# Five x buffers in the halo, an interleaved first own sub, gate decays inside gate and up, and a later cast of w_down in a hybrid decoder layer

## The chip, the cores and the metric

The program runs on the 8 NeuronCores of one Trainium2 chip, as eight independent programs with different data. Each core has TensorE (PE, matmuls into PSUM), VectorE (DVE), ScalarE (ACT, table functions), GpSimd (POOL) and SyncE (SP, here only a queue of DMAs); each runs its own instruction stream in order, and the streams meet by semaphores alone. DMAs are issued from SP's and POOL's streams. The metric is the device time in microseconds of the slowest core.

## What is computed

One decoder layer on 4 prompts of 8192 tokens (D = 1024) and on 32 short samples. Cut to what matters:

```python
xn = rmsnorm(x, norm_mix)
u, gate, q, k, v = project_in(xn, w_in)          # one matmul, 1024 -> 2560
uc = causal_depthwise_conv(u, w=4)               # width-4 convolution
r, i = sigmoid(block_diag(uc, w_a)), sigmoid(block_diag(uc, w_x))
a = exp(-8 * r * softplus(-lam))
h_t = a_t * h_{t-1} + sqrt(1 - a_t**2) * (i_t * uc_t)   # a scan over the tokens
y_lru = h * gelu(gate)
y_att = dilated sliding-window attention, three (window, dilation) patterns, weighted by denominators
x = x + concat(rmsnorm(y_lru), rmsnorm(y_att)) @ w_out
x = x + (silu(xn2 @ w_gate) * (xn2 @ w_up)) @ w_down     # xn2 = rmsnorm(x)
y = rmsnorm(x)
```

## The kernel before

Each core owns 4096 tokens of a prompt, in 8 subs of 512 tokens (n = 8 to 15), and a sample sub of 16 tokens (n = 16). Ahead of them come 8 halo subs (n = 0 to 7): the 4096 tokens before the own ones, of which only the recurrent state (u, convolution, gates, scan) and, from n = 4, keys and values are needed.

**Halo sub n.** The x of a sub comes in 4 blocks of 128 tokens, 512 KB each (`sp_x`, line 432). ACT squares a block and sums it (`act_sq_x`, lines 974 to 986), POOL turns the sum into a scale (`pool_x`, 1600 to 1608), DVE multiplies (`dve_xnb`, 1247), PE transposes (`pe_T`, 608), DVE copies the result to `xnT` (1255). PE projects (`pe_groups`, 651 and 659). Then per channel chunk c of four: DVE convolves (`dve_conv`, 1311 and 1314), ACT converts to bf16 (`act_ucb`, 1037), PE multiplies by the two gate matrices (`pe_gate`, 683 and 684), ACT takes two tanh (`act_tanh`, 1046 and 1048), the decay, an exponential and a square (`act_decay`, 1055 and 1061), and at the end of the sub the root (`act_root`, 1067); DVE multiplies (`dve_w`, 1326) and scans (`dve_scan`, 1342 to 1349). The order of each engine is written out by hand (`act_halo`, `dve_halo`, `pe_halo`). All x blocks go through two buffers `xa`, block b in buffer b % 2, so that blocks 2 and 3 of a sub load only after blocks 0 and 1 were normalized. On ACT the square of block 2 of the next sub stands before the tanh of chunk 0, that of block 3 before the tanh of chunk 2.

**Weights, on POOL, in the same time.** A list `PIECES` (line 35) of 72 pieces of 128 rows is loaded, cast with a gain by POOL (`pool_piece`, 1660 and 1668) and, for w_gate and w_up, written to scratch in HBM as bf16 (1670); the 24 first (`NP1`) are w_in and w_out, which stay in SBUF (`wres`, `w_out_bf`). Per halo sub POOL does four parts of 3 pieces (2 from n = 4), with the scales of x between the parts and three copies of w_down with a cast from HBM to HBM in part 3 (line 1779). In sub 5 SP stores the 20 tiles of w_in to scratch (`wi_s`, 562).

**Sub 8.** First all 20 groups of its projections, then convolution and gates chunk by chunk (`act_GU(7)`, `dve_GU(7)`: the first half of the gate and up routine without its matmuls), with the squares of sub 9 between them, then decays, roots and attention 8 (`pe_DB(7)` and so on).

**Steady state, n = 8 to 15.** Three stages: AC, the output projection of n with the projections of n + 1; GU, gate and up of n, 22 steps f of 16 matmuls (820), with silu on ACT (1158) and the product on DVE (1463), in two pairs of PSUM banks in turn, and convolution and gates of n + 1 and x of n + 2 between them; DB, down of n (844) between the 28 units of attention n + 1. A unit is scores (PE, 703 and 708), an exponential (ACT, 1195), a mask (DVE, 1488 to 1494), values (PE, 729 and 733). Twelve down steps of four matmuls stand ahead of the second unit's scores. The decays and roots of n + 1 stand on ACT at the head of DB (`act_DB`, 1176), between three loads of function tables. After attention POOL squares its results (1731, 1739) for the norm of the two groups (`pe_ssq`, 746), which the output projection needs. A ring of 8 weight tiles of 256 KB (`ring`) is filled by SP.

## Time and profile before

| what | value |
|---|---|
| median of 3 runs | 2488.07 us (2486.24 to 2492.13) |
| profiled execution | 2485.36 us, its slowest core's span 2483.8 us |
| spans of the 8 cores | 2468.0 to 2483.8 us |
| PE, DVE, ACT, POOL busy | 79%, 48%, 39%, 20% of the span |
| halo subs 0 to 7 | about 61 to 438 us |
| sub 8 until its first exponential | 438 to 520 us |
| attention 8 | 520 to 589 us |
| steady state, a sub | about 220 to 230 us |

The rows below are of the slowest core, core 2. A busy share is of an engine's own instructions, without issue and semaphores; a wait is put down to the releaser that came last. Stages are cut by hand from the timeline: a halo sub begins with DVE's scan of the sub before.

### The profile page before, as it was taken

The page shows a single profiled execution, that of the slowest core. Times are in us where ns is not written, and L with a number is a line of the kernel's source. Part 1 is how long each engine was busy: PE and PEld are TensorE (multiplying, and loading weights), DVE is VectorE, ACT ScalarE, POOL GpSimd, SP SyncE. Part 2 cuts the span into 40 slices and gives each one's busy share as a digit, 9 for nine tenths or more (in the row PEclk, how much of TensorE's full clock was granted, in tenths as well). Part 3 has the DMA queues.
Part 4 walks back from the last instruction along what each step waited for, and adds up shares of the span by engine and source line. Part 5 has one row for each costly group of instructions (what it writes and reads, how often), then busy time and mean ns, then how long its engine had stood idle before and what let it go on. Part 6 is the DMA issues. An engine that isn't in the chain of part 4 may idle for free.

```text
span 2483.8 us, 39400 instructions; the slowest of 8 cores (2468.0 to 2483.8 us)
## 1 busy us (share of the span) xinstructions
PE 1952.4 (79%) x12734; PEld 964.5 (39%) x12734; DVE 1183.4 (48%) x1823; ACT 978.8 (39%) x1471; POOL 499.0 (20%) x731
## 2 busy tenths in 40 slices
PE   0423746648998998999899889989988997698754
PEld 0111322324444444444444444444444444344432
DVE  1686757544434545543454555355444535622221
ACT  1555547354345235434523542443345235322120
POOL 3577754011000101100120111011101101211200
PEclk9755878857999999999999999999999999898766
DMA  6678894121552562455256335524642552465536
GB/s 129 180 221 234 231 251 136 43 86 52 182 145 77 182 184 81 137 187 144 82 170 212 86 124 195 174 56 142 231 122 94 190 164 64 151 212 167 174 101 216
DMA packets 173295, 373.18 MB, mean 150 GB/s; under 512 B 29382, under 2 KB 35398, under 8 KB 173098
## 3 DMA queue, kind: packets, MB, share of 16 engines
q1 hardware_dynamic: 142666, 282.96, 37.3%
q0 software_dynamic: 30432, 87.71, 12.3%
q8 instruction: 110, 1.80, 0.3%
q14 instruction: 87, 0.71, 0.1%
HBM read 324.79 MB, written 57.32 MB: 154 GB/s over the span
## 4 chain that ended last, share of the span: by engine, by line
PE 59%; ACT 11%; DVE 10%; issue 8%; DMA 6%; SPq 3%; POOL 2%; ACTq 0%; DVEq 0%; POOLq 0%
PE psum L820 24%; PE psum L844 9%; PE psum L659 8%; PE psum L770 5%; ACT mem_g L1195 4%; PE psum L651 4%; PE psum L733 3%; DMA mem_x<-xs 2%; DVE mem_w L1314 2%; PE psum L708 2%; DVE mem_g L1491 1%; DMA wg_s<-mem_r 1%; ACT mem_t L1055 1%; DMA mem_r<-wu_s 1%; DVE mem_g L1376 1%
## 5 line engine op out<-in xcount | busy, mean ns | idle before, releaser
L820 PE MATMUL psum<-mem_g,mem_r 128*128 128x512 bf16 (+1 forms) x3168 | 633.9, 356 | 21.5 <-DMA mem_r<-wg_s 11.0
L820 PEld LDWEIGHTS psum<-mem_g,mem_r 128*128 128x128 bf16 x3168 | 287.3, 99 | 349.8 <-issue 24.6
L844 PE MATMUL psum<-mem_r,mem_g 128*128 128x512 bf16 (+1 forms) x1452 | 370.3, 399 | 12.3 <-DVE xnT L1255 9.3
L1195 ACT ACTIVATE mem_g<-psum 128x1024 bf16<-128x1024 f32 x224 | 229.1, 1023 | 277.2 <-PE psum L708 213.9
L1463 DVE TENSOR_TENSOR mem_g<-mem_q,psum 128x512 bf16<-128x512 f32 (+1 forms) x198 | 124.6, 629 | 425.4 <-PE psum L820 424.2
L1158 ACT ACTIVATE mem_q<-psum 128x512 f32<-128x512 f32 (+1 forms) x198 | 109.1, 551 | 459.9 <-PE psum L820 433.8
L659 PE MATMUL psum<-xnT,mem_r 128*128 128x512 bf16 (+1 forms) x1024 | 207.8, 355 | 11.4 <-DVE mem_q L1268 10.7
L844 PEld LDWEIGHTS psum<-mem_r,mem_g 128*128 128x128 bf16 (+1 forms) x1452 | 139.1, 102 | 159.7 <-issue 43.1
L683 PE MATMUL psum<-mem_u,Wa_bd 128*128 128x512 bf16 x64 | 28.5, 446 | 172.4 <-ACT mem_u L1037 145.1
L733 PE MATMUL psum<-mem_g,mem_kv 128*128 128x128 bf16 x1280 | 110.7, 237 | 60.3 <-DVE mem_g L1491 38.0
L1491 DVE TENSOR_TENSOR mem_g<-mem_g,mxa 128x1024 bf16<-128x1024 bf16 x128 | 97.7, 769 | 123.2 <-ACT mem_g L1195 123.2
L1731 POOL TENSOR_TENSOR mem_x<-mem_q 128x512 bf16<-128x512 bf16 (+1 forms) x36 | 40.5, 1126 | 527.5 <-DVE mem_q L1353 437.4
L659 PE MATMUL psum<-xnT,mem_g 128*128 128x512 bf16 x512 | 129.3, 416 | 15.2 <-DVE xnT L1255 8.4
L770 PE MATMUL psum<-w_out_bf,mem_q 128*128 128x512 bf16 (+1 forms) x528 | 132.7, 409 | 5.0 <-DVE mem_g L1376 4.0
L659 PEld LDWEIGHTS psum<-xnT,mem_r 128*128 128x128 bf16 x1024 | 91.1, 98 | 111.0 <-issue 14.1
L1314 DVE SCALAR_TENSOR_TENSOR mem_w<-u_main,cw,mem_w 128x512 f32<-128x512 f32 x144 | 119.6, 831 | 15.5 <-DVE mem_w L1311 0.5
L1606 POOL TENSOR_SCALAR rstd_x<-ssq_x 128x1 f32<-128x1 f32 (+1 forms) x65 | 19.8, 305 | 501.5 <-ACT mem_x L986 499.9
L608 PE MATMUL psum<-ident_b,mem_x 128*128 128x128 bf16 (+1 forms) x520 | 49.0, 253 | 90.4 <-DVE mem_x L1247 75.0
L733 PEld LDWEIGHTS psum<-mem_g,mem_kv 128*128 128x128 bf16 x1280 | 83.9, 106 | 83.6 <-issue 82.3
L1739 POOL TENSOR_TENSOR mem_x<-mem_q 128x512 bf16<-128x512 bf16 (+1 forms) x36 | 37.5, 1045 | 361.5 <-DVE mem_q L1481 317.4
L1019 ACT ACTIVATE mem_kv<-psum 128x512 bf16<-128x512 f32 x48 | 28.6, 595 | 182.8 <-PE psum L651 182.8
L1344 DVE TENSOR_TENSOR_SCAN mem_w<-mem_t,hstate,mem_w 128x512 f32<-128x512 f32 x64 | 89.2, 1394 | 7.4 <-DVE mem_w L1342 0.9
(189 smaller groups left out, 2631.1 us busy)
## 6 DMA issues: line engine op xcount, KB each, us to landing
mem_r<-wg_s SPq DMA_DIRECT2D x198, 256.0 KB, 4.0
mem_r<-wu_s SPq DMA_DIRECT2D x198, 256.0 KB, 3.8
mem_r<-wd_s SPq DMA_DIRECT2D x198, 256.0 KB, 2.7
mem_r<-wi_s SPq DMA_DIRECT2D x160, 256.0 KB, 3.4
mem_x<-xs SPq DMA_DIRECT2D x46, 512.0 KB, 4.4
mem_g<-xs SPq DMA_DIRECT2D x32, 512.0 KB, 5.1
o_y<-mem_g SPq DMA_DIRECT2D x32, 512.0 KB, 3.3
mem_q<-xs SPq DMA_DIRECT2D x18, 512.0 KB, 6.0
```

Source lines behind the costliest of these rows:

```text
L651: m = pe.matmul(bank(pb)[0:m_rows, :].rearrange("p (c d) -> p c d", c=4), lhsT=xnT[:, kc, rows], rhs=w[:, k0:k0 + 4, kc, :], start=(kc == ...
L659: m = pe.matmul(bank(pb)[:, 0:NT], lhsT=w[:, k0, kc, :], rhs=xnT[:, kc, 0:NT], start=(kc == 0), stop=(kc == 7))
L733: m = pe.matmul(ob[:, r * 128:(r + 1) * 128], lhsT=Vr[:, (n - 4 + kb) % 5, r * VR + hs:r * VR + hs + 128], rhs=ex, start=False, stop=(u == ...
L770: m = pe.matmul(bank(P(n) + 2 * h + z)[0:bs, :], lhsT=y[:, c, ts], rhs=w_out_bf[:, 4 * z + c, h * 512:(h + 1) * 512], start=(c == 0), stop ...
L820: m = pe.matmul(bank(b0 + (w == "u"))[:, 0:NT], lhsT=ring[:, slot_of(n, k), kc, :], rhs=xn2T[:, kc, 0:NT], start=(kc == 0), stop=(kc == 7))
L844: m = pe.matmul(bank(Q(n) + blk)[0:bs, :], lhsT=hmid[:, f, blk * bs:(blk + 1) * bs], rhs=wd[:, (f % 2) * 512:(f % 2 + 1) * 512], start=(f ...
L1158: act.activation(out=sg[f % 2][:, 0:NT], in_=bank(P(n) + 2 * (f % 2))[:, 0:NT], func=AF.Silu).then_inc(*act_ffn.on(n, "sg", f))
L1195: act.activation(out=E[g % 3], in_=bank(P(n), 2), func=AF.Exp, scale=0.125).then_inc(*act_att.on(m, "exp", g))
L1314: dve.scalar_tensor_tensor(out=uv, in0=taps[j], scalar=cw[:, c, j:j + 1], in1=uv, op0=ALU.mult, op1=ALU.add).then_inc(*dve_gates.on(n, *(( ...
L1344: dve.tensor_tensor_scan(out=h, data0=thr[:, c, :], data1=h, initial=hstate[:, c:c + 1], op0=ALU.mult, op1=ALU.add).then_inc(*dve_gates.on ...
L1463: dve.tensor_tensor(out=hmid[:, f, 0:NT], in0=sg[f % 2][:, 0:NT], in1=bank(b0 + 1)[:, 0:NT], op=ALU.mult).then_inc(*dve_ffn.on(n, "h", f))
L1491: m = dve.tensor_tensor(out=e2, in0=e2, in1=mxa[:, :].unsqueeze(1).to_broadcast([128, 2, 512]), op=ALU.mult)
```

## The change

1. `xa` gets five buffers: one in `mem_x` as before, and four in the room of `w_out_bf` (`mem_o`), used by subs 0 to 9, one per block. SP loads block b of sub n + 1 when block b of sub n is normalized. The squares of these subs write to two buffers of their own (`xsq`) instead of `xnb`, and on ACT they stand behind tanh and decay of chunk 0 and behind the eviction of the first v.
2. w_out's pieces go to the end of the list (64 pieces before them, `NP2`), each part of a halo sub takes 2 pieces, and w_out is cast once the last x block of sub 9 has been normalized. All 22 copies of w_down are issued by POOL after that.
3. Sub 8: `act_first`, `dve_first` and a new order on PE put convolution and gates between the projections; the squares of sub 9 stand between the gates; two of its four blocks are transposed ahead of attention 8, two in its units 1 and 2.
4. In GU the decays of n + 1 follow silu f = 11 and the roots silu f = 16, each between two table loads, and from f = 12 three pairs of banks are used in turn. `act_DB` keeps one table load.

```diff
-PIECES = [("kv", kc) for kc in range(8)] + [("gq", kc) for kc in range(8)] + [("wo", kc) for kc in range(8)]
+PIECES = [("kv", kc) for kc in range(8)] + [("gq", kc) for kc in range(8)]
 PIECES += [(w, kc, t) for t in range(3) for w in "gu" for kc in range(8)]
-NP1 = 24
+PIECES += [("wo", kc) for kc in range(8)]
+NP1 = 16
+NP2 = 64
...
-        xa = [view(mem_x, 0, [128, D]), view(mem_q, 8256, [128, D])]
+        xa = [view(mem_x, 0, [128, D])] + [view(mem_o, 4096 * i, [128, D]) for i in range(4)]
+        xsq = [view(mem_q, 8256 + 2048 * i, [128, D], BF16) for i in range(2)]
...
         def xslot(n, blk):
-            return blk % 2 if n <= 8 else 0
+            return 1 + blk if n <= 9 else 0
...
-            if n <= 8:
-                if blk >= 2:
-                    sp.wait_ge(*dve_norm.at(n, "xnb", blk - 2))
-                elif n > 0:
-                    sp.wait_ge(*dve_norm.at(n - 1, "xnb", blk + 2))
+            if n <= 9:
+                if n > 0:
+                    sp.wait_ge(*dve_norm.at(n - 1, "xnb", blk))
...
+        def ffn_bank(n, f):
+
+            return (P(n), P(n) + 2)[f % 2] if f < 12 else (P(n), P(n) + 2, Q(n))[f % 3]
...
-            pe_groups(pe, 8, 0, 99)
             for c in range(4):
+                pe_groups(pe, 8, 3 * c + 3 if c else 0, 3 * c + 6)
                 pe_gate(pe, 8, c)
-            for blk in range(4):
-                pe_T(pe, 9, blk)
+            pe_groups(pe, 8, 15, 20)
+            pe_T(pe, 9, 0)
+            pe_T(pe, 9, 1)
             pe_DB(pe, 7)
...
             out_of(("k", 0), ("k", 1))
-            act_sq_x(act, n + 1, 2)
             act_tanh(act, n, 0)
             act_decay(act, n, 0)
+            act_sq_x(act, n + 1, 2)
...
+        def act_first(act):
+
+            act_groups(act, 8, [("u", c) for c in range(4)])
+            act_ucb(act, 8, 0)
+            act_groups(act, 8, [("g", 0), ("g", 1)])
+            act_tanh(act, 8, 0)
+            act_ucb(act, 8, 1)
+            act_groups(act, 8, [("g", 2), ("g", 3)])
+            act_tanh(act, 8, 1)
+            act_ucb(act, 8, 2)
+            act_sq_x(act, 9, 2)
+            act_tanh(act, 8, 2)
+            act_ucb(act, 8, 3)
+            act_sq_x(act, 9, 3)
+            act_tanh(act, 8, 3)
+            act.preload_act_table_set("exp_and_others")
+            for c in range(4):
+                act_decay(act, 8, c)
+            act_groups(act, 8, [("v", blk) for blk in range(4)])
+            act.preload_act_table_set("sqrt_and_others")
+            for c in range(4):
+                act_root(act, 8, c)
...
+                if f == 11 and n + 1 <= SMP:
+                    act.preload_act_table_set("exp_and_others")
+                    for c in range(4):
+                        act_decay(act, n + 1, c)
+                    act.preload_act_table_set("silu_and_others")
+                if f == 16 and n + 1 <= SMP:
+                    act.preload_act_table_set("sqrt_and_others")
+                    for c in range(4):
+                        act_root(act, n + 1, c)
+                    act.preload_act_table_set("silu_and_others")
...
-            act.preload_act_table_set("natural_log_exp_and_others")
-            for c in range(4):
-                act_decay(act, m, c)
-            act.preload_act_table_set("sqrt_and_others")
-            for c in range(4):
-                act_root(act, m, c)
             act.preload_act_table_set("natural_log_exp_and_others")
...
+        def dve_first(dve):
+            for c in range(4):
+                dve_scan(dve, 7, c)
+                dve_conv(dve, 8, c)
+                if c == 1:
+                    dve_groups(dve, 8, [("q", 0)])
+                    dve_w(dve, 8, 0)
+                    dve_xnb(dve, 9, 0)
+                if c == 2:
+                    dve_groups(dve, 8, [("q", 1), ("q", 2)])
+                    dve_w(dve, 8, 1)
+                    dve_xnb(dve, 9, 1)
+            dve_carry(dve, 8)
+            dve_groups(dve, 8, [("q", 3), ("k", 0)])
+            dve_w(dve, 8, 2)
+            dve_groups(dve, 8, [("k", 1), ("k", 2)])
+            dve_w(dve, 8, 3)
+            dve_groups(dve, 8, [("k", 3)] + [("v", blk) for blk in range(4)])
+            for blk in range(2):
+                dve_xnT(dve, 9, blk)
+                dve_xnb(dve, 9, blk + 2)
...
-                        for f in range(3 * n, min(3 * n + 3, NFF)):
-                            pool.dma_start(out=wd_s[:, f // 2, :, f % 2, :].rearrange("h p n -> p h n"),
-                                           in_=w_down[f * 128:(f + 1) * 128, :].rearrange("p (h n) -> p h n", h=2)).then_inc(*wd_out.on(f))
...
-                    for _ in range(3 if n < 4 else 2):
+                    for _ in range(2):
                         pool_piece(pool, i)
                         i += 1
+            pool_x(pool, 9, 2)
+            pool_x(pool, 9, 3)
             pool_stores(pool, 8)
             while i < len(PIECES):
                 pool_piece(pool, i)
                 i += 1
-            pool_GU(pool, 7)
+            for f in range(NFF):
+                pool.dma_start(out=wd_s[:, f // 2, :, f % 2, :].rearrange("h p n -> p h n"),
+                               in_=w_down[f * 128:(f + 1) * 128, :].rearrange("p (h n) -> p h n", h=2)).then_inc(*wd_out.on(f))
```

## Rows read from the trace of the kernel before

**Rows 1.** Stages: length, busy time per engine, granted clock, DMA share, GB/s.
```profile
core 2: us, PE busy (x) PEld busy (x) DVE busy (x) ACT busy (x) POOL busy (x), PEclk, DMA share, GB/s
189.60:241.70 52.10, 15.45 (x72) 6.95 (x72) 36.58 (x42) 25.89 (x42) 37.20 (x47) 0.60 0.86 226
291.50:334.20 42.70, 30.71 (x139) 13.15 (x138) 34.64 (x45) 28.39 (x47) 31.92 (x42) 0.86 0.78 214
334.20:399.30 65.10, 30.39 (x138) 13.12 (x137) 32.06 (x45) 28.40 (x47) 28.48 (x38) 0.76 0.83 228
...
438.30:470.00 31.70, 30.36 (x142) 13.65 (x140) 16.77 (x27) 8.24 (x13) 0.49 (x1) 1.00 0.00 1
470.00:520.30 50.30, 11.77 (x64) 5.43 (x61) 20.04 (x31) 26.65 (x39) 5.30 (x12) 0.56 0.43 140
520.30:588.90 68.60, 44.24 (x441) 31.92 (x442) 35.37 (x47) 33.77 (x38) 9.50 (x7) 0.50 0.01 2
...
641.70:719.50 77.80, 77.80 (x385) 36.25 (x384) 31.87 (x49) 25.22 (x43) 4.31 (x10) 1.00 0.64 198
```

**Rows 2.** Waits of DVE, ACT, POOL, 61 to 440 us: total, times, longest.
```profile
DVE mem_w L1326 <- ACT psum L1048: 45.6, 11, 23.5
...
DVE mem_x L1247 <- POOL rstd_x L1608: 8.1, 4, 2.6
...
ACT mem_x L986 <- DMA mem_x<-xs: 66.7, 8, 24.9
...
POOL mem_r L1668 <- DMA wg_s<-mem_r: 14.5, 5, 8.5
```

**Rows 3.** Timeline of POOL: start, duration, instruction; w_down copies, two casts.
```profile
97.49 2.07 POOL L1779 DMA_DIRECT2D wd_s<-w_down  x3
...
265.13 1.34 POOL L1668 TENSOR_SCALAR mem_r<-mem_r,g_ffn 128x1024 bf16<-128x1024 f32 x1
...
268.57 1.12 POOL L1668 TENSOR_SCALAR mem_r<-mem_r,g_ffn 128x1024 bf16<-128x1024 f32 x1
```

**Rows 4.** DMA issues, 60 to 440 us: size, median us to landing.
```profile
wd_s<-w_down POOLq DMA_DIRECT2D x22, 256.0 KB, 10.2
wi_s<-mem_g SPq DMA_DIRECT2D x20, 256.0 KB, 18.2
```

**Rows 5.** Convolution steps: ns (min, median, max) in the span; mean in the halo.
```profile
L1314 DVE SCALAR_TENSOR_TENSOR mem_w<-u_main,cw,mem_w x144: 750/752/2310, 67.1 to 1997.8; 128x512 f32<-128x512 f32 x144
...
L1314 DVE SCALAR_TENSOR_TENSOR mem_w<-u_main,cw,mem_w 128x512 f32<-128x512 f32 x48 | 47.5, 989 | 5.1
```

**Rows 6.** Timeline of sub 8: start, duration, instruction, idle time before it.
```profile
442.05 24.33 PE L659 MATMUL psum<-xnT,mem_g 128*128 128x512 bf16 x112 [1.34 <-ACT u_main L1004]
...
476.39 0.58 PE L683 MATMUL psum<-mem_u,Wa_bd 128*128 128x512 bf16 x1 [3.10 <-ACT mem_u L1037]
...
506.66 1.06 ACT L986 ACTIVATE mem_x<-mem_x 128x1024 bf16<-128x1024 f32 x1 [7.53 <-DMA mem_x<-xs]
...
509.97 1.01 PE L608 MATMUL psum<-ident_b,mem_x 128*128 128x128 bf16 x8 [7.37 <-DVE mem_x L1247]
...
520.34 1.02 ACT L1195 ACTIVATE mem_g<-psum 128x1024 bf16<-128x1024 f32 x1
```

**Rows 7.** Timeline of ACT after gate and up of sub 8.
```profile
721.51 0.81 ACT L1055 ACTIVATE mem_t<-mem_t,cvec 128x512 f32<-128x512 f32 x1
...
727.56 1.28 ACT L1183 ACT_TABLE_LOAD   x1
728.86 2.56 ACT L1067 ACTIVATE u_main<-u_main,quarter_t 128x512 f32<-128x512 f32 x4
```

**Rows 8.** Timeline of PE there: second scores, first values, and their waits.
```profile
733.89 0.40 PE L703 MATMUL psum<-mem_q,mem_kv 64*128 64x128 bf16 x8 [0.21 <-ACT mem_g L1195]
...
734.95 0.61 PE L729 MATMUL psum<-mem_g,mem_kv 128*128 128x128 bf16 x8 [0.65 <-DVE mem_g L1488]
```

**Rows 9.** Timeline of PE in the sample's stage: second transposes of the cache.
```profile
2271.69 1.09 PE L897 MATMUL psum<-ident_f,mem_kv 128*128 128x128 f32 x4 [3.21 <-ACT mem_kv L1205]
```

More of the change, by code:

```diff
@@ L546, in sync_program @@
             sp_x(sp, 0, 3)
[L547 to L548 removed]
+            for blk in range(4):
+                sp_x(sp, 1, blk)
             for n in range(8):
[L550 to L554 removed]
+                for blk in range(4):
+                    sp_x(sp, n + 2, blk)
                 if n >= 5:
@@ L878, in pe_DB @@
             for g in range(NU):
+                if n == 7 and g in (1, 2):
+                    pe_T(pe, 9, g + 1)
                 if n >= 8:
@@ L1104, in act_halo @@
                 act.preload_act_table_set("gelu_apprx_tanh_and_others")
-                act_groups(act, 8, [g for g in groups(8) if evac_by_act(8, g[0])])
+                act_sq_x(act, 9, 0)
+                act_sq_x(act, 9, 1)
+        def act_first(act):
[19 more added lines that the diff above has]
+                act_root(act, 8, c)
         def act_out_y(act, n, blk):
@@ L1231, in scalar_program @@
                 act_halo(act, n)
[L1232 removed]
+            act_first(act)
             act_DB(act, 7)
@@ L1513, in dve_DB @@
                 dve_mask(dve, m, g)
+                if n == 7 and g in (1, 2):
+                    dve_xnT(dve, 9, g + 1)
                 if g in (2, 4, 9):
@@ L1580, in vector_program @@
                 dve_halo(dve, n)
-            for c in range(4):
-                dve_scan(dve, 7, c)
-            dve_groups(dve, 8, groups(8))
-            dve_GU(dve, 7)
+            dve_first(dve)
             dve_DB(dve, 7)
@@ L1642, in pool_load @@
                     pool.wait_ge(*act_setup.at("u", 7))
+                if i >= NP2:
+                    pool.dma_start(out=cv_f[i % 3], in_=w_out[rows, :]).then_inc(*cvf_in[i % 3].on(i))
+                    return
                 c0, cn = 1024 * p[2], (768 if p[2] == 2 else 1024)
```

109 lines of the change are left out of this document (56 added, 53 removed).

## The prediction

> **What bounds the kernel now.** I read the table of stages first: it gives each stage its busy engines and its granted clock. In a whole gate and up stage TensorE (PE) is busy for all of 77.8 us [rows 1]; there nothing can be won, only lost. In the first half no engine is full. Of the eight halo subs, counted from 0, sub 5 takes 42.7 us, sub 3 52.1 and sub 6 65.1, while VectorE (DVE) is busy for 32 to 37 us in each of these and PE for 15 to 31 [rows 1]. So a halo sub is DVE's work plus DVE's waits. The table of waits says which: between 61 and 440 us DVE waits 45.6 us for ScalarE (ACT) to finish the gate tanh, and 8.1 us for the x scale from GpSimd (POOL) [rows 2]. Neither is ACT's or POOL's own work. ACT had waited 66.7 us for x blocks from DMA [rows 2], because with two x buffers the square of block 2 is queued ahead of the tanh and its load can only start once block 0 is normalized. The longest single wait for the tanh, 23.5 us, lies in sub 6, behind the store of the input tiles. Sub 5 has neither wait: 42.7 us is what the cycle costs when x is early.
>
> Between the halo and attention 8 lie 82 us (438.3 to 520.3). After the projections PE is busy for 11.8 of 50.3 us [rows 1]: convolution, gates and the four x blocks of sub 9 run there one after another, each x block waiting for its own load, the last one 7.53 us, PE after it 7.37 us [rows 6]. Then come decays, roots and three table loads before the first exponential at 520.34 [rows 6].
>
> In the steady half the same decays and roots follow the last silu: a table load, decays from 721.51, a table load of 1.28 us, roots to 731.4, a table load, then the exponential [rows 7]. But PE has twelve down steps to do meanwhile and waits at the end only 0.21 us for the exponential and 0.65 us for the mask [rows 8].
>
> **Part 1, four x buffers in the halo.** Removed: the waits of [rows 2], 45.6 + 8.1 = 53.7 us, since the squares now sit behind tanh and decay of chunk 0 and their x was loaded a sub earlier. What is late next? DVE itself, and POOL, which still serves the scales between weight pieces. A piece costs POOL 3.44 us from cast to cast [rows 3]; four pieces lie ahead of the scale of block 2, 13.8 us, and by the DVE timeline that scale is due some 15 us after the previous one: cover of about 1 us, gone whenever a piece waits for its store (8.5 us at worst [rows 2]). I take 1 us back in each of five subs, 5 us. The store of the 20 input tiles to scratch (18.2 us to landing [rows 4]) stays at the head of sub 6. It hits the next x loads no more (they are a sub ahead), but still POOL's pieces: 8 us back. The last halo sub gets pieces that it had not: 1 us back. Start: the third and fourth block are still issued behind SyncE's constants, so only 1 us is won.
>
> Weight traffic: w_down's 22 copies and w_out's loads leave the halo, and three pieces per part become two. Eight pieces (by their shapes 512 KB in, 256 KB out) and four x blocks of 512 KB are 8.4 MB a sub; sub 3 moved 226 GB/s [rows 1], at which 8.4 MB need 37 us, so bandwidth does not set a 42 us cycle. Fewer casts also disturb DVE less: one convolution step takes 752 ns at the median of the whole run but 989 ns on average in the halo [rows 5]. With a ninth of the casts gone I take 4 us (0 to 12). A row and a rule meet here. The Trainium skill (SBUF — State Buffer, "SBUF: two separate sides") says that VectorE and GpSimd take a shared port pair as an exclusive lock and that the loser fully blocks; the spread of 750 to 2310 ns in [rows 5] agrees. By it eight casts fewer at 1.1 us would give up to 9 us in place of 4.
> Part 1: 53.7 − 5 − 8 − 1 + 1 + 4 = 45 us; bounds 20 (POOL takes back 5 us a sub) and 65 (nothing taken back, 12 us from calmer DVE).
>
> **Part 2, sub 8.** 112 matmuls of the projection take 24.33 us [rows 6], 1.74 us per group of 8, so 20 groups are 34.8 us. Among them now stand the gates (8 matmuls of 0.58 us at the lower clock, 5 us), and the evictions: q and k are evicted by DVE, which does convolutions of about 3.3 us in between, with two psum banks. Laying the two orders beside each other I find stalls of 4 us at the first u (ACT squares two x blocks first), 1 at the second gate, 3 and 5 at q3 and k1, 4 at the third v, behind four decays of ACT (1.5 us from one to the next, [rows 7]). That is 57 us from 438.3, with table loads and roots (1.28 + 2.56 + 1.28, [rows 7]) 58 to 62 until the first exponential, which runs partly beside the last groups: 496, where it was 520.3. Gain 24 us; without the stalls it would be 32, with all of DVE's convolutions in series 10. Against it: blocks 2 and 3 of sub 9 are transposed inside attention 8, 1.01 us of PE each [rows 6], with two DVE copies; and POOL's eight w_out casts fall on its masks. I charge 6 us for both (0 to 10). w_down's 22 copies are issued behind them, 22 × 0.69 = 15 us of POOL (three take 2.07 us [rows 3]), ahead of the squares of attention 8; they end some 35 us before attention does, so they cost nothing unless issue blocks (rival below). New waits: POOL's first w_out cast waits for the last normalized x block of sub 9, and behind it on POOL stand only the w_out casts, those copies and the squares. SyncE is moved past nothing that is due: it waits for the last w_out cast and then loads ring tiles needed some 45 us later. Part 2: 18 us; bounds 4 and 30.
>
> **Part 3, decays and roots inside gate and up.** ACT is busy for 25.2 of 77.8 us there [rows 1]. At f = 11 it gets 1.28 + 4 × 1.5 + 1.28 = 8.6 us at a stretch, at f = 16 1.28 + 2.56 + 1.28 = 5.1 us. PE takes 77.8 / 22 = 3.5 us a step, and with the third bank pair it needs the silu of step 12 only after the up half of 11 and all of 12 to 14, 12 us after the gate half of 11. ACT, with 0.6 us for each silu, is back after 0.6 + 8.6 + 0.6 = 9.8. Cover 2 us; were it gone, each stall of PE would count 8 times. Queued behind the burst on ACT are silu 12 and 13 and the square of the third x block, which still comes a step before DVE asks for it. Won: the two waits of [rows 8], 0.86 us, and six repeats of them of 0.87 to 2.6 us, 8 us together; and in the stage of the sample PE's wait of 3.21 us [rows 9]. Part 3: 11 us; bounds 0 and 15. The rule against it: the Trainium skill (ScalarE: Activation LUTs, "Table sets: the hidden batching unit") wants all calls of one table set done before switching, and the change switches seven times a sub where five were enough. By it the part loses 2 × 1.28 × 8 = 20 us in place of winning 11. The row of ACT's busy share says the loads fall in idle time.
>
> **Sum.** 45 + 18 + 11 = 74 us off the profiled 2485.4 gives 2411; the median shown is 2.7 us above the profiled execution, so 2414 us. I shade this by 4 us, as all three parts rest on covers of 1 to 2 us: 2418.
>
> **Rivals.** (a) POOL paces the halo: the scales come late in every sub because pieces wait for their stores; for it, [rows 2] (POOL waits of up to 8.5 us), against it sub 5 with 42.7 us under full traffic. Halo gain 20 to 25: 2440 us. (b) DVE, less disturbed and without waits, shortens its cycle below 42 us, to the 35 us of busy time plus 4: 3 us more in six subs, and sub 8 without stalls: 2392 us. (c) Slower: POOL's issue of the 22 w_down copies blocks until earlier ones land. They land in 10.2 us [rows 4]; one at a time they are 224 us, the squares of sub 8 behind them come some 180 us late and its output projection with them: 2418 + 180 = 2598. It turns to slower than before once more than 70 us are added to the 35 us of cover, that is if each copy holds POOL for over 5 us. Against it, three in a row issued in 2.07 us while each took 10 [rows 3, 4]. (d) ACT's table loads are on the path after all: 2418 + 31 = 2449. (e) The change does not do what it says: x arrives no earlier since DMA is the limit; 52 us cycles stay, only parts 2 and 3 count: 2460.
>
> **How the numbers follow.** Forecast 0.50, (a) 0.18, (b) 0.17, (c) 0.04, (d) 0.05, (e) 0.06. The forecast's own range is 2400 to 2435. The range 2388 to 2458 leaves out (c), (e) and a third of (b). About 0.2%, 5 us, is what a measurement can tell from no change; faster 0.94, within 0.02, slower 0.04.
>
> **What would show it.** The halo's DVE waits for the tanh near zero, and cycles of 40 to 44 us; the projection of sub 8 starting near 395 us; the first exponential of attention 8 some 58 us after it; PE without gaps at f = 12 to 18, and no wait of the second score group. I am wrong if POOL rows stand where x loads stood, if PE waits for silu at f = 15, or if the squares of sub 8 come after its attention.

## The result, and the profile after

| what | before | after |
|---|---|---|
| median | 2490.1 us (2486.24 to 2493.88, 4 runs) | 2417.85 us (2414.33 to 2419.17, 4 runs) |
| profiled execution, its slowest span | 2485.36, 2483.8 us | 2418.6, 2417.1 us |
| PE, DVE, ACT, POOL busy | 79%, 48%, 39%, 20% | 80%, 49%, 41%, 21% |

After over before is 0.971, with a 95% interval of 0.9692 to 0.9728: faster, by 72 us. Line numbers moved with the edits: PE's L654 in after is L659 of before, ACT's L1237 is L1195, DVE's L1372 is L1326, POOL's L1863 is L1779.

The stages of after, core 2, the same view as [rows 1]: sub 3, sub 5, sub 6; then from the first scan of sub 7 to the first exponential, from there to the last exponential of attention 8, and gate and up of sub 8.

```profile
core 2: us, PE busy (x) PEld busy (x) DVE busy (x) ACT busy (x) POOL busy (x), PEclk, DMA share, GB/s
180.96:224.80 43.84, 15.63 (x71) 7.04 (x71) 35.43 (x41) 24.56 (x38) 26.93 (x33) 0.61 0.64 192
269.52:312.38 42.86, 28.69 (x133) 12.54 (x136) 35.83 (x46) 28.40 (x47) 29.12 (x37) 0.88 0.76 235
312.38:356.38 44.00, 30.96 (x134) 13.51 (x136) 32.92 (x46) 28.39 (x47) 25.27 (x37) 0.81 0.96 307
393.58:456.74 63.16, 43.19 (x188) 18.19 (x188) 36.10 (x53) 32.81 (x51) 13.80 (x20) 0.90 0.23 73
456.74:534.07 77.33, 44.89 (x457) 33.03 (x459) 43.59 (x50) 33.83 (x38) 36.83 (x41) 0.52 0.94 154
590.60:668.40 77.80, 75.84 (x370) 35.36 (x376) 33.22 (x52) 37.49 (x58) 3.50 (x8) 1.00 0.64 198
```

Every halo sub now costs what sub 5 cost before: 52.1 and 65.1 us became 43.8 and 44.0, and sub 5 itself stayed at 42.9 (42.7). Attention 8 got longer, not shorter: 77.3 us for 68.6, with POOL busy for 36.8 us of it instead of 9.5 and DVE for 43.6 instead of 35.4. Gate and up is as long as before, 75.74 us from the first silu of sub 8 to its last in both kernels (each of cores 0 to 3), although ACT is now busy for 37.5 us of the stretch shown instead of 25.2.

The waits of the halo in after, 61 to 400 us (total, times, longest), answer to [rows 2].

```profile
ACT mem_u L1051 <- DVE mem_w L1360: 52.4, 25, 4.6
POOL mem_r L1739 <- DMA wu_s<-mem_r: 10.2, 3, 7.5
DVE mem_w L1372 <- ACT psum L1062: 7.3, 7, 1.8
DVE mem_x L1293 <- POOL rstd_x L1675: 4.3, 3, 2.6
```

DVE's wait for the tanh fell from 45.6 to 7.3 us, that for the scale from 8.1 to 4.3. ACT's 66.7 us of waiting for x are gone; what ACT waits for now is DVE's convolution.

The timeline of core 2 after (start, duration, instruction, idle time before it), in five places: sub 8 and its first exponential, attention 8, gate and up of sub 8, the head of its down stage, and the sample. It answers to [rows 6 to 9].

```profile
394.39 3.04 PE L654 MATMUL psum<-xnT,mem_g 128*128 128x512 bf16 x11
399.38 7.07 PE L654 MATMUL psum<-xnT,mem_g 128*128 128x512 bf16 x32 [1.95 <-ACT u_main L1018]
...
414.28 0.38 PE L680 MATMUL psum<-mem_u,Wa_bd 128*128 128x512 bf16 x1 [1.54 <-DVE mem_w L1372]
...
421.14 1.89 PE L654 MATMUL psum<-xnT,mem_g 128*128 128x512 bf16 x8 [2.81 <-DVE mem_q L1316]
...
429.50 5.30 PE L654 MATMUL psum<-xnT,mem_g 128*128 128x512 bf16 x16 [4.31 <-DVE mem_q L1316]
...
444.38 6.38 PE L646 MATMUL psum<-mem_g,xnT 128*128 128x512 bf16 x16 [3.97 <-ACT mem_kv L1033]
451.58 1.28 ACT L1141 ACT_TABLE_LOAD   x1
...
454.70 1.95 DVE L1390 TENSOR_TENSOR_SCAN mem_w<-mem_t,hstate,mem_w 128x512 f32<-128x512 f32 x1
456.74 1.02 ACT L1237 ACTIVATE mem_g<-psum 128x1024 bf16<-128x1024 f32 x1
...
472.24 14.81 POOL L1863 DMA_DIRECT2D wd_s<-w_down  x22
487.07 5.91 POOL L1802 TENSOR_TENSOR mem_x<-mem_q 128x512 bf16<-128x512 bf16 x4
491.05 4.08 DVE L1559 TENSOR_TENSOR mem_g<-mem_g,mxa 128x1024 bf16<-128x1024 bf16 x2
494.68 1.01 PE L729 MATMUL psum<-mem_g,mem_kv 128*128 128x128 bf16 x8 [6.95 <-DVE mem_g L1559]
...
630.03 1.28 ACT L1205 ACT_TABLE_LOAD   x1
631.32 0.81 ACT L1069 ACTIVATE mem_t<-mem_t,cvec 128x512 f32<-128x512 f32 x1
634.73 13.98 PE L825 MATMUL psum<-mem_g,mem_r 128*128 128x512 bf16 x63
...
679.30 0.40 PE L699 MATMUL psum<-mem_q,mem_kv 64*128 64x128 bf16 x8
679.63 0.62 PE L725 MATMUL psum<-mem_g,mem_kv 128*128 128x128 bf16 x8
...
2204.55 0.63 PE L907 MATMUL psum<-ident_f,mem_kv 128*128 128x128 f32 x4 [0.84 <-ACT mem_kv L1247]
```

Sub 8's projection starts at 394 us; the five waits above are 14.6 us together, and the first exponential comes at 456.74. In attention 8 the copies of w_down hold POOL for 14.8 us, the four squares that had queued behind them run back to back, and two masks of DVE that overlap them take 4.08 us, where the pair took 2.12 us in the kernel before; PE then waits 6.95 us. The pair before:

```profile
548.90 2.12 DVE L1491 TENSOR_TENSOR mem_g<-mem_g,mxa 128x1024 bf16<-128x1024 bf16 x2
```

In gate and up PE runs 63 matmuls without a break beside the decays. The second scores and the first values have no wait left, for 0.21 and 0.65 in [rows 8]; the sample's waits, 3.21 us at most [rows 9], are 0.84 to 1.2 here.

For the comparison of runs I cut each trace into six stages: halo (first instruction to the first scan of sub 7), sub 8 (to the first exponential of attention 8), attention 8 (to its 28th exponential), the stretch to the first exponential of attention 9, the six subs up to that of attention 15, and the rest. The table is the mean of cores 0 to 3. On the chip of the first four experiments cores 4 to 7 ran some 15 to 42 us behind cores 0 to 3 whatever the kernel, the one before too; so all runs are compared on cores 0 to 3. Each row is one execution. Where runs share a stage's code, its means agree within 2 us in the halo (392.5 to 394.4 in after, e3, e4, e7 and e8) and within 0.5 us in attention 8 (74.0 to 74.4 in after, e1, e3, e6, e8 and e10); whole spans of one kernel differ by some 4 us between executions (after: 2407.3 to 2411.0).

| run | halo | sub 8 | attention 8 | to 9 | six subs | rest | span |
|---|---|---|---|---|---|---|---|
| before | 436.1 | 80.9 | 65.5 | 146.7 | 1326.3 | 421.6 | 2477.0 |
| after | 392.6 | 62.4 | 74.0 | 141.3 | 1316.7 | 424.0 | 2411.0 |
| e1 two buffers | 405.0 | 61.7 | 74.4 | 140.9 | 1316.4 | 423.9 | 2422.3 |
| e2 w_down in the halo | 399.3 | 61.3 | 70.1 | 140.8 | 1317.9 | 423.5 | 2412.9 |
| e3 decays behind | 394.4 | 62.5 | 74.4 | 147.3 | 1328.5 | 426.0 | 2433.2 |
| e4 sub 8 in series | 392.5 | 70.0 | 73.7 | 141.3 | 1318.2 | 423.9 | 2419.7 |
| e5 three pieces | 396.3 | 62.7 | 75.0 | 141.0 | 1316.9 | 424.5 | 2416.3 |
| e6 squares first | 389.6 | 60.9 | 74.3 | 141.0 | 1314.9 | 426.0 | 2406.8 |
| e7 casts on ACT | 393.2 | 62.7 | 74.7 | 140.8 | 1315.9 | 423.4 | 2410.7 |
| e8 lead 6 | 392.6 | 61.7 | 74.4 | 141.4 | 1315.0 | 423.7 | 2408.8 |
| e9 three gains | 388.7 | 60.2 | 68.6 | 148.5 | 1315.3 | 421.1 | 2402.4 |
| e10 two buffers, squares first | 414.0 | 61.2 | 74.3 | 140.9 | 1317.4 | 423.6 | 2431.5 |
| e11 old halo | 437.1 | 60.2 | 70.0 | 141.3 | 1316.5 | 423.0 | 2448.1 |
| e12 casts denser | 388.4 | 60.9 | 68.9 | 141.8 | 1317.1 | 424.0 | 2401.1 |

So of 66.0 us, the halo gave 43.5, sub 8 and its attention 18.5 − 8.5 = 10.0, the rest 12.5.

### The profile page after: what moved, and what is told of

Its sections match the earlier page's. It is cut to its first block, busy times and chain, and to the rows that moved or that the text cites. A ratio compares the mean times of both kernels' runs of the same rounds, so it can differ in the third digit from the quotient of the medians.

```text
span 2417.1 us, 39323 instructions; the slowest of 8 cores (2405.0 to 2417.1 us)
## 1 busy us (share of the span) xinstructions
PE 1925.1 (80%) x12526; PEld 958.3 (40%) x12734; DVE 1189.7 (49%) x1823; ACT 996.0 (41%) x1486; POOL 500.3 (21%) x731
## 4 chain that ended last, share of the span: by engine, by line
PE 63%; DVE 14%; ACT 8%; issue 8%; DMA 3%; SPq 2%; POOL 1%; DVEq 0%; ACTq 0%; POOLq 0%
PE psum L825 25%; PE psum L852 12%; PE psum L654 8%; PE psum L766 4%; PE psum L646 4%; ACT mem_g L1237 3%; DVE mem_w L1360 3%; PE psum L729 3%; DVE mem_w L1390 2%; PE psum L704 2%; DVE mem_g L1559 2%; DVE mem_g L1444 1%; PE psum L907 1%; PE psum L725 1%; DMA mem_r<-wu_s 1%
## 5 line engine op out<-in xcount | busy, mean ns | idle before, releaser
L825 PE MATMUL psum<-mem_g,mem_r 128*128 128x512 bf16 (+1 forms) x3104 | 627.4, 356 | 25.1 <-DMA mem_r<-wu_s 10.8
L1237 ACT ACTIVATE mem_g<-psum 128x1024 bf16<-128x1024 f32 x224 | 229.2, 1023 | 353.6 <-PE psum L704 211.8
L852 PE MATMUL psum<-mem_r,mem_g 128*128 128x512 bf16 (+1 forms) x1365 | 350.1, 396 | 20.5 <-DVE xnT L1301 9.3
L654 PE MATMUL psum<-xnT,mem_r 128*128 128x512 bf16 (+1 forms) x995 | 205.6, 355 | 13.3 <-DVE mem_q L1314 10.8
L852 PEld LDWEIGHTS psum<-mem_r,mem_g 128*128 128x128 bf16 (+1 forms) x1452 | 138.1, 101 | 160.0 <-issue 43.5
L654 PE MATMUL psum<-xnT,mem_g 128*128 128x512 bf16 x500 | 130.7, 422 | 24.2 <-DVE xnT L1301 9.8
L654 PEld LDWEIGHTS psum<-xnT,mem_r 128*128 128x128 bf16 x1024 | 91.2, 99 | 111.7 <-issue 15.2
L766 PE MATMUL psum<-mem_o,mem_q 128*128 128x512 bf16 (+1 forms) x518 | 126.9, 401 | 7.4 <-DVE mem_g L1444 6.2
L680 PE MATMUL psum<-mem_u,Wa_bd 128*128 128x512 bf16 x58 | 25.2, 435 | 102.3 <-ACT mem_u L1051 100.8
L1556 DVE TENSOR_TENSOR mem_g<-mem_g,m 128x1024 bf16<-128x1024 bf16 x64 | 44.8, 700 | 106.5 <-ACT mem_g L1237 106.4
```

The costliest lines, as they stand in the source:

```text
L654: m = pe.matmul(bank(pb)[:, 0:NT], lhsT=w[:, k0, kc, :], rhs=xnT[:, kc, 0:NT], start=(kc == 0), stop=(kc == 7))
L766: m = pe.matmul(bank(P(n) + 2 * h + z)[0:bs, :], lhsT=y[:, c, ts], rhs=w_out_bf[:, 4 * z + c, h * 512:(h + 1) * 512], start=(c == 0), stop ...
L825: m = pe.matmul(bank(b0 + (w == "u"))[:, 0:NT], lhsT=ring[:, slot_of(n, k), kc, :], rhs=xn2T[:, kc, 0:NT], start=(kc == 0), stop=(kc == 7))
L852: m = pe.matmul(bank(Q(n) + blk)[0:bs, :], lhsT=hmid[:, f, blk * bs:(blk + 1) * bs], rhs=wd[:, (f % 2) * 512:(f % 2 + 1) * 512], start=(f ...
L1237: act.activation(out=E[g % 3], in_=bank(P(n), 2), func=AF.Exp, scale=0.125).then_inc(*act_att.on(m, "exp", g))
```

## The experiments

All are edits of the changed kernel; each diff is cut to what matters.

**e1, two x buffers.**

```diff
-            return 1 + blk if n <= 9 else 0
+            return 1 + blk % 2 if n <= 9 else 0
...
-                if n > 0:
-                    sp.wait_ge(*dve_norm.at(n - 1, "xnb", blk))
+                if blk >= 2:
+                    sp.wait_ge(*dve_norm.at(n, "xnb", blk - 2))
+                elif n > 0:
+                    sp.wait_ge(*dve_norm.at(n - 1, "xnb", blk + 2))
```

> The changed kernel with two x buffers in the halo instead of four, in the loading order and with the waits of the kernel before; the squares stay where the change put them. Theory (the buffers won the 45 us): a block of x can again only load once the block two ahead is normalized, ACT waits for x and DVE for the tanh, some 40 us in all; 2418 + 38 = 2456 us (2446 to 2468), DVE's waits for the tanh back at 30 us or more. Rival 1 (the squares' new place behind tanh and decay does it): the tanh is no longer queued behind the load, 2418 + 8 = 2426. Rival 2 (fewer weight transfers and casts do it): 2418 to 2420.

The halo grew by 12.4 us, not 38, and all of that lies in sub 6 (56.3 us for 43.9), where the store of w_in's tiles holds the x loads up. Waits of its halo on core 2, 61 to 415 us:

```profile
ACT mem_q L1006 <- DMA mem_o<-xs: 33.5, 9, 17.4
DVE mem_w L1378 <- ACT psum L1068: 9.7, 8, 2.9
DVE mem_x L1299 <- POOL rstd_x L1681: 11.5, 2, 10.6
```

ACT waits for x again, half as long as before. With the squares behind the tanh, DVE hardly feels it there (9.7 us for 7.3); what it feels is one late scale in sub 6. ACT's longest wait for x (17.4 us) ends with a square, POOL waits 9.8 us for that square, and DVE 10.6 us for POOL. My theory for this run fell; the first rival was nearest, at 2426.

**e2, w_down's copies back in the halo**, three a sub; the loop behind w_out is taken out.

```diff
                     if part == 3:
+                        for f in range(3 * n, min(3 * n + 3, NFF)):
+                            pool.dma_start(out=wd_s[:, f // 2, :, f % 2, :].rearrange("h p n -> p h n"),
...
                         if n >= 4:
                             pool_stores(pool, n)
```

> The changed kernel with w_down's 22 copies back in the halo, three a sub, as in the kernel before. Theory (traffic is not what sets a halo sub): each sub loses the 2 us that POOL takes to issue three copies at most, 0 to 5 us in the halo, and attention 8 wins up to 3 us since POOL's squares are no longer queued behind 14.8 us of issues: 2419 us (2415 to 2423). Rival (the traffic of the copies slowed the halo before): 1 MB less per sub of 8 MB is an eighth of 42 us, 5 us a sub in those that DMA paces, 2418 + 20 = 2438.

Both halves showed, on cores 0 to 3: the halo lost 6.7 us, a little more than the 0 to 5 expected, attention 8 won 3.9 us, sub 8 another 1.1; the span is 1.9 us longer. On core 2 DVE's waits for the scale in the halo are 10.6 us for 4.3, those for the tanh 7.7 for 7.3. With four buffers, then, the traffic of the copies is not worth the 20 us of the rival.

**e3, decays and roots behind the last silu**, the third pair of banks kept; the blocks at f = 11 and f = 16 are taken out of `act_GU`.

```diff
+            if n >= 8:
+                act.preload_act_table_set("natural_log_exp_and_others")
+                for c in range(4):
+                    act_decay(act, m, c)
+                act.preload_act_table_set("sqrt_and_others")
+                for c in range(4):
+                    act_root(act, m, c)
             act.preload_act_table_set("natural_log_exp_and_others")
```

> The changed kernel with decays and roots of subs 9 to 15 and of the sample back behind the last silu; the third pair of banks stays. Theory (part 3 of the sum): 7 times the wait before the first and second score group, and the wait of the sample: 2418 + 11.5 = 2429.5 us (2427 to 2432), PE waiting about 1 to 2 us in each attention stage from the second on for the exponential or the mask. Rival (two more table loads a sub inside gate and up cost as much as they save; what was won in the steady half is from the third pair of banks): 2418 to 2421.

Slower by 22.2 us on cores 0 to 3, 19.8 of them from the end of attention 8 on: more than the 12.5 that the change had won there. (Other executions of e3 took 2426.3 to 2437.1 us on these cores, so its loss is 15 us or more.) From one sub's last silu to the next, subs 8 to 15 took 1541.0 us before, 1531.8 after and 1547.1 here, 6 us more than before. 3.9 of those are in the last sub (218.6 us for 214.7), and the cores of one run differ there by as much (213.8 to 217.4 before). Whether the third pair of banks costs anything without the moved decays stays open.

**e4, sub 8 in the order of before.**

```diff
-            for c in range(4):
-                pe_groups(pe, 8, 3 * c + 3 if c else 0, 3 * c + 6)
-                pe_gate(pe, 8, c)
-            pe_groups(pe, 8, 15, 20)
-            pe_T(pe, 9, 0)
-            pe_T(pe, 9, 1)
+            pe_groups(pe, 8, 0, 99)
+            for c in range(4):
+                pe_gate(pe, 8, c)
+            for blk in range(4):
+                pe_T(pe, 9, blk)
...
-            act_first(act)
+            act_GU(act, 7)
...
-            dve_first(dve)
+            for c in range(4):
+                dve_scan(dve, 7, c)
+            dve_groups(dve, 8, groups(8))
+            dve_GU(dve, 7)
```

> The changed kernel with sub 8 in the order of the kernel before: all projections first, then convolution, gates and the four blocks of sub 9, and none of the transposes inside attention 8; the x buffers and w_out's casts stay. Theory (the two orders differ by DVE's convolutions in series, 4 of 3.3 us, and the gates, less the waits that the interleaving brought): first exponential 71 us after the last halo scan starts in place of 63, attention 8 shorter by 2 us for the transposes: 2418 + 6 = 2424 us (2420 to 2430). Rival 1 (the interleaving alone is worth the whole 18.9 us of sub 8): 2437. Rival 2 (only the early x blocks count): 2416 to 2418.

Sub 8 took 70.0 us (71 expected), so of the 18.5 us won there the interleaving is 7.6; the other 10.9 I put down to the early x blocks, which no run undoes by themselves. Attention 8 without the two blocks of transposes took 73.7 us for 74.0: they cost 0.3 us.

**e5, three pieces a part.**

```diff
-                    for _ in range(2):
-                        pool_piece(pool, i)
-                        i += 1
+                    for _ in range(3 if n < 4 else 2):
+                        if i < NP2:
+                            pool_piece(pool, i)
+                            i += 1
```

> The changed kernel with GpSimd serving three weight pieces a part in the first four subs, as before the change, instead of two; four buffers and the squares' place stay. Two buffers gave back 12 us only, so the other 31 us of the halo have another cause. Theory (the pieces): three pieces of 3.44 us ahead of each x scale make subs 2 and 3, the first with stores, 50 us long instead of 43.5, 10 to 14 us in all, less 1 us in the last subs, which then have fewer pieces: 2418 + 11 = 2429 us. Rival (the squares' place): 2418 to 2421.

Only 3.7 us in the halo, but the cycles tell how: scan to scan, subs 1 to 7 took 43.2, 48.8, 49.4, 45.6, 40.7, 38.5 and 37.7 us (mean of all cores), for 41.5, 42.3, 43.5, 43.6, 43.9, 43.3 and 41.8 in the changed kernel. Twelve pieces in a sub make 43 to 49 us, eight some 41 to 46, none 38: by estimate about 0.9 us for each piece ((49 − 38) / 12). Pulling the pieces forward moves the time more than it adds any. What DVE waits for is the scale; core 0, 61 to 430 us, where the changed kernel has 3.4 us:

```profile
DVE mem_x L1293 <- POOL rstd_x L1675: 18.9, 7, 5.9
```

The x loads land no later than in the changed kernel (5.1 us at the median for 5.5, core 2, 100 to 300 us). GpSimd is late by itself: behind 18.5 of the 18.9 us (mean of cores 0 to 3) it came to the scale straight from its work on the weights, without waiting for ACT.

**e6, squares ahead of the tanh.**

```diff
             out_of(("k", 0), ("k", 1))
+            act_sq_x(act, n + 1, 2)
             act_tanh(act, n, 0)
             act_decay(act, n, 0)
-            act_sq_x(act, n + 1, 2)
...
             out_of(("v", 0))
-            act_sq_x(act, n + 1, 3)
             act_ucb(act, n, 2)
+            act_sq_x(act, n + 1, 3)
```

> The changed kernel with ACT's squares of the third and fourth x block put back ahead of the tanh they were queued in front of before the change; four buffers and two pieces a part stay. Theory (with x there a sub early the square costs its own 1 us, not a wait): 1 to 2 us a sub, 2418 + 8 = 2426 us at most. Rival (the squares' place is what won the 31 us that the buffers did not): 2418 + 25 = 2443 us.

Neither: the halo got 3.0 us shorter, the median 2412.0 us. With four buffers the old place is the better one, probably since the scales come earlier (DVE waits 2.8 us for them on core 2, for 4.3).

**e7, w_out's casts on ACT**, their loads issued by SP.

```diff
+                if n == 7 and g % 3 == 1 and g < 24:
+                    act_wo_cast(act, g // 3)
...
+        def act_wo_cast(act, kc):
+            i = NP2 + kc
+            act.wait_ge(*dve_norm.at(9, "xnb", 3))
+            act.wait_ge(*wo_in[i % 3].at(kc))
+            act.activation(out=w_out_bf[:, kc, :], in_=cv_f[i % 3], func=AF.Copy, scale=g_o[:, kc:kc + 1]).then_inc(*act_wo.on(kc))
```

> The changed kernel with w_out's eight casts on ACT, one behind every third exponential of attention 8, and their loads issued by SyncE; w_down's copies so come 8 to 20 us earlier on GpSimd. Attention 8 takes 74.0 us in the changed kernel (mean of cores 0 to 3) and 65.5 in the one before. Theory (GpSimd's casts and the four squares back to back behind the copies slow the masks of DVE): 67 us, and 2418 - 7 = 2411 us (2408 to 2414). Rival 1 (the transposes or the projection's late evictions cost the 8.5 us): 2417 to 2419. Rival 2 (ACT has no room, each cast delays an exponential by its 1.1 us): 2418 + 2 = 2420.

Attention 8 stayed at 74.7 us, but for another reason. Its timeline on core 2:

```profile
455.99 1.28 DVE L1409 TENSOR_TENSOR_SCAN mem_w<-mem_t,hstate,mem_w 128x512 f32<-128x512 f32 x1
...
467.87 1.01 PE L736 MATMUL psum<-mem_g,mem_kv 128*128 128x128 bf16 x8 [8.11 <-DMA mem_kv<-Vscr]
```

The scan that took 1.95 us beside a cast takes 1.28, and the 13th exponential follows the 12th by 3.6 us instead of 8.3 (mean of the cores). But w_down's copies, no longer behind the casts, now stand ahead of the load of the strided V rows; it lands after 11.1 us instead of 4.3, and PE waits 8.11 us for it. The gap shows in the interval from the second to the third exponential, 9.5 us on cores 0 to 3. In e9 and e12, where the copies come later, it is 3.1 and 3.6, and attention 8 takes 68.6 and 68.9 us, about the number expected. That POOL's work slowed the scans is shown: with the casts on ACT all 16 scans of sub 8 on cores 0 to 3 take 1.28 or 1.29 us, while 11 of the 16 take 1.87 to 1.95 us in the changed kernel and all of them 1.28 or 1.29 in the one before.

**e8, 6 leading down steps.**

```diff
-            return 12 + 4 * (g // UNITS) + (20 * (g - g // UNITS) + 23) // 24
+            return 6 + 4 * (g // UNITS) + (26 * (g - g // UNITS) + 23) // 24
```

> The changed kernel with 6 of the 44 down steps ahead of the second group of scores instead of 12, the other six spread over the 28 units of attention. With the decays inside gate and up the first exponential comes 0.5 us after the first scores, and the leading steps now make ACT and DVE wait 6.3 us for the second. Theory: attention starts 5 us earlier in each of 7 subs and PE has more to do beside each mask; 2418 - 25 = 2393 us (2383 to 2408). Rival (the stage is as long as PE's and DVE's work after the last silu whatever the order; the steps that are spread only fill other gaps): 2412 to 2418, and up to 2425 if a group of scores then waits for its exponential.

The rival held: 2413.6 us, a ratio to before of 0.9692 (0.9626 to 0.9759), not to be told from the change's. The means of subs 8 to 14 on cores 0 to 3 show where the head start went, counted from the start of the last silu:

| us after the last silu | before | after | e8 |
|---|---|---|---|
| first exponential | 13.17 | 6.92 | 6.92 |
| second | 14.83 | 14.26 | 9.08 |
| 8th | 29.95 | 28.52 | 24.81 |
| 28th | 81.39 | 79.98 | 79.35 |

5.2 us ahead at the second exponential, 0.6 at the last. PE's waits in the down stage of sub 8 (core 2), first the changed kernel, then e8:

```profile
PE psum L729 <- DVE mem_g L1559: 6.0, 8, 2.0
PE psum L725 <- DVE mem_g L1556: 3.7, 4, 3.0
PE psum L729 <- DVE mem_g L1562: 2.6, 4, 1.3
```

```profile
PE psum L729 <- DVE mem_g L1559: 10.7, 10, 3.0
PE psum L725 <- DVE mem_q L1549: 1.1, 2, 0.6
```

All of PE's waits there are 15.3 us after and 14.3 in e8: the stage is as long as PE's work and the masks behind DVE's scans make it.

**e9, three gains together:** e6, e7, e8, and the copies of w_down between POOL's two loops of squares.

```diff
             for c in range(4):
                 pool.wait_ge(*dve_gates.at(m, "ylru", c))
...
+            if n == 7:
+                for f in range(NFF):
+                    pool.dma_start(out=wd_s[:, f // 2, :, f % 2, :].rearrange("h p n -> p h n"),
...
             for c in range(4):
                 if m < SMP:
```

> Together: the squares of x ahead of the tanh (halo 388.2 us in place of 392.5, mean of the cores), w_out's casts on ACT, 6 leading down steps, and w_down's copies behind GpSimd's four squares of the first attention, so that they no longer delay the load of the strided V rows, for which TensorE waited 8.1 us in the run with the casts on ACT. Theory: attention 8 then takes 67 us in place of 74.1, and the three gains add: 2418 - 4 - 7 - 3.5 = 2403.5 us (2399 to 2408). Rival (the copies delay something else in attention 8, or the slow scans were due to the copies and not to the casts): 2410 to 2414.

Attention 8 fell to 68.6 us, but the stretch behind it grew from 141.3 to 148.5. The timeline of core 0:

```profile
540.12 0.75 DVE L1488 SCALAR_TENSOR_TENSOR mem_g<-psum,rstd_mix,mem_g 128x512 f32<-128x512 f32 x1 [10.40 <-DMA mem_g<-xs]
```

SP held the residual rows back until the last of the casts, which stood behind the 23rd exponential. Ratio to before 0.9712 (0.9699 to 0.9725): nothing beyond the change.

**e10, both halves of part 1 undone** (the edits of e1 and e6).

> The changed kernel with both halves of part 1 undone at once: two x buffers and the squares ahead of the tanh; two pieces a part stay, w_down's copies stay out. The halo (start to the first scan of sub 7, mean of the undisturbed cores) takes 434.4 us before, 392.5 in the changed kernel, 405.0 with two buffers alone, 388.2 with the squares alone. Theory (either half alone keeps the tanh from queueing behind the load; with both undone it does): 420 us, 2418 + 27 = 2445. Rival (the two add up): 400.7 us, 2418 + 8 = 2426, and what the halo won lies in GpSimd's work.

Halo 414.0 us, between the two. Either half alone costs 12.4 and −3.0 us, both together 21.4: the squares queue for x in front of the tanh again. Waits of its halo, core 2:

```profile
ACT mem_q L1006 <- DMA mem_o<-xs: 53.5, 9, 19.0
DVE mem_w L1378 <- ACT psum L1068: 29.4, 13, 16.2
```

**e11, the old halo** (e10 and e2, three pieces a part in the first four subs, and eight pieces more).

```diff
-PIECES = [("kv", kc) for kc in range(8)] + [("gq", kc) for kc in range(8)]
+PIECES = [("kv", kc) for kc in range(8)] + 2 * [("gq", kc) for kc in range(8)]
...
-NP1 = 16
-NP2 = 64
+NP1 = 24
+NP2 = 72
```

> As the run with two buffers and the squares first, and with GpSimd's old load in the halo as well: 72 pieces instead of 64 (eight of them repeat a cast that was made already), three a part in the first four subs, and w_down's copies three a sub. Sub 8 and the steady half are those of the changed kernel. If the halo's 42 us are the buffers, the squares' place and GpSimd's load together, all of it comes back: halo 434 us, 2418 + 42 - 4 for the shorter attention 8 = 2456 us (2448 to 2464). Rival (something else of the change, the squares' own scratch tile or the order of the loads at the start, won part of it): halo 410 to 425 us.

Halo 437.1 us (436.1 before): all of it came back. GpSimd's old load is 437.1 − 414.0 = 23.1 us of that. The waits of its halo, core 2:

```profile
ACT mem_q L1006 <- DMA mem_o<-xs: 59.4, 8, 20.4
DVE mem_w L1378 <- ACT psum L1068: 38.2, 12, 20.8
DVE mem_x L1299 <- POOL rstd_x L1681: 9.9, 4, 4.2
```

Against e10 DVE waits 8.8 us more for the tanh and 9.9 more for the scale, together 18.7 of the 23.1. At every one of the scale's waits GpSimd came straight from its own work, as in the kernel before (10.0 and 10.4 us, means of cores 0 to 3). Not separated here is the DMA traffic of the added loads and copies: the x blocks land after 6.1 us at the median for 5.3 in e10 (core 2, 100 to 300 us), and with two buffers that time is part of the loop. Sub by sub (cores 0 to 3), sub 3 took 51.0 us before, 43.8 in e10 and 52.1 here; sub 6 took 64.8, 58.1 and 62.6.

**e12, casts denser, residual rows first.**

```diff
-                if n == 7 and g % 3 == 1 and g < 24:
-                    act_wo_cast(act, g // 3)
+                if n == 7 and g % 2 == 1 and g < 16:
+                    act_wo_cast(act, g // 2)
...
+            sp_res(sp, 8, 0)
+            sp_res(sp, 8, 1)
             for kc in range(3, 8):
                 sp_wo(sp, kc)
```

> As the run that joined the three gains, with a cast behind every second exponential instead of every third, and with the first two residual blocks loaded ahead of the wait for the casts. There attention 8 fell from 74.1 to 68.7 us, but DVE then waited 10.4 us for a residual block, because SyncE held the input tiles and the residuals back until the eighth cast behind exponential 22 and the copies of w_down were in front of them. Theory (that wait is all that was lost): the stretch from the last exponential of attention 8 to the first of attention 9 goes from 148.4 us back to 141.3: 2415 - 7 = 2408 us, and 2405 to 2410 with the copies still beside the loads. Rival (the copies themselves hold up the loads of sub 8, wherever these are issued): 2413 to 2416.

The stretch is back at 141.8 us, attention 8 at 68.9. Its wait for the residual rows on core 0:

```profile
DVE mem_g L1490 <- DMA mem_g<-xs: 3.6, 1, 3.6
```

2409.3 us, a ratio to before of 0.9667 (0.9654 to 0.968): below the change's 0.971 (0.9692 to 0.9728), so this version beats both kernels, by some 10 us on the changed one (spans of cores 0 to 3: 2401.1 for 2411.0).

## Why the prediction came out as it did

The forecast was 2418 and the median is 2417.85 us. That the two meet is partly luck. The parts were to give 74 us and gave 66.0 on cores 0 to 3; part 2 was 8 us too high, the 4 us of shading, taken for other reasons, stood in for part of that, and the medians differ by 72 us where the two profiled executions differ by 66.8.

**Part 1, 45 us; measured 43.5.** The size was right and the split was not. The step that failed is "Removed: the waits of [rows 2], 45.6 + 8.1 = 53.7 us", put down to the buffers and the squares' place. These two are worth 21.4 us (e10), and the buffers alone 12.4, all in sub 6 (e1). The squares' new place is worth the difference of 9.0 with two buffers and loses 3.0 us once four are there (e6). The other 23.1 us are GpSimd's load (e11 against e10), from which I had taken 4 us, as "fewer casts also disturb DVE less". So "Neither is ACT's or POOL's own work" was wrong for POOL: at each of its 8.1 us it came to the scale straight from its weights. The excess of sub 3 is this load (43.8 us without it, 52.1 with it), most of that of sub 6 the buffers and squares. The prices hold in this order of undoing; with four buffers, three pieces a part cost 3.7 us (e5) and w_down's copies 6.7 (e2), and the eight pieces of w_out were not run there.

That the load made the scales late is shown (e5, e11). That late scales also made squares and tanh late, 8.8 us of e11's waits, is my reading of the loop; the traffic is a rival there. The waits of [rows 2] named ACT and DMA for the larger part, who came last, and GpSimd for 8.1 us only.

DVE's calm gave nothing: it was busy for 237.8 us over subs 1 to 7 before and is for 240.8 now (mean of cores 0 to 3), and the convolution step of [rows 5] takes 969 ns in the halo, for 989. The losses that I set against the waits were off too: sub 6 behind the store cost 1.1 us more than sub 5 (core 2), not 8; the last halo sub lost 2.8 us (41.9 for 39.1), not 1; the start won 6.8 us (first scan of sub 0 at 92.3 us for 99.1), not 1. The reading of sub 5 held by half: 42.7 us is the cycle when x is early and GpSimd has eight pieces to do, and all subs are at 41 to 44 now. Without pieces it is 38 to 39 us (sub 7 before, 39.1; the last two subs of e5), which I had not seen.

**Part 2, 18 us; measured 10.0.** The mechanism was right; two terms were off. Sub 8: 18.9 us on core 2 where I took 24. The stalls that I had found by laying the orders beside each other are there (1.95, 1.54, 2.81, 4.31 and 3.97 us, 14.6 for 17). What failed is that the first exponential "runs partly beside the last groups": the last 16 matmuls, behind a wait of 3.97 us, took 6.38 us in place of 2 × 1.74, at a granted clock of 0.56 (near the lower level of 1.2 GHz; the 16 before them took 3.62 us). Table load, roots and table load (451.58 to 456.74) then came behind the last v, in series, 63.2 us after the start and not 58. Attention 8: 8.5 us lost where I charged 6. The transposes cost 0.3 (e4), the squares batched behind w_down's copies 3.9 (e2). The other 4.3 lie ahead of the ninth exponential, beside the casts (23.8 us from the first to the ninth, 19.6 before). With the casts on ACT that stretch still takes 22.7 and 23.1 us (e9, e12), of which one cast on ACT holds 1.0 (3.9 us for 2.9 from the eighth to the ninth); so some 2 us of the loss stay unexplained. That the copies "cost nothing unless issue blocks" was wrong in a way that I had not listed: issue does not block, but it makes POOL's four squares run back to back upon the masks (e2: 3.9 us), and the copies in flight delay the loads behind them (e7).

A row and a rule met here too. A scan takes 1.95 us beside a cast of POOL and 1.28 with that cast on ACT. In the changed kernel each of the 11 slow scans ends 1.07 to 1.09 us behind the end of the POOL instruction that ran at its start: it waited for it. The Trainium skill (SBUF — State Buffer, "SBUF: two separate sides") has ACT outside the port pair that VectorE and GpSimd share, and e7 and e12 agree with it: there all 16 scans of sub 8 on cores 0 to 3 are at 1.28 or 1.29 us. In the halo the 9 us in place of 4 did not come.

**Part 3, 11 us; measured 12.5.** Of it 9.2 lie between the last silus of subs 8 and 15 (1541.0 to 1531.8, predicted 8) and 3.9 behind the last silu of sub 15 (219.93 to 216.06, predicted 3). PE has no gap at f = 12 to 18 and no wait for the second scores, as said. That only the waits count and not the length of the decays was the step that mattered: the first exponential moved up 6.25 us, the last 1.4. The Trainium skill (ScalarE: Activation LUTs, "Table sets: the hidden batching unit") wants one table set finished before the next; by it the part would have lost 20 us. The trace disagrees: each load takes 1.28 us in a stage that is as long with them as without (75.74 us from first silu to last), as ACT otherwise waits for PE there, and putting the calls together again (e3) lost 19.8.

**Rivals.** (a) POOL pacing the halo did not come true at 2440, but in kind it was half the truth: a piece costs 0.9 us of a sub (e5). (b) fell: the cycles are 41 to 44 us, and 38 only where no pieces are left (e5). (c) fell: 22 copies were issued in 14.81 us. (d) fell with e3. (e) fell with the cycles of 42 to 44 us.

## What to carry to other kernels

A wait names the last link of a loop: where several engines feed each other in turn (x, square, scale, tanh), undo the suspects one at a time and then together before crediting one of them; two buffers alone cost 12 us here, together with the old order and load 44. Work that is moved out of one stage needs a place where its engine's neighbours are idle too: beside eight casts on GpSimd VectorE's scans took 1.9 us for 1.28, and with the casts on ScalarE and the copies behind the squares attention 8 went from 74.0 to 68.9 us, still 3.4 above the kernel before. And a head start of 5 us at the head of a stage is worth what is left of it at its end, here 0.6.
